# A block of gated linear attention and stick-breaking attention on eight cores: x by feature chunk, row norm after the products, scans by decay chunk

## The chip, the cores and the metric

The kernel runs as one launch on the 8 cores of one Trainium2 chip. Each core has a matrix engine (TensorE, PE in the profile, with its weight loads as PEld), a vector engine (VectorE, DVE), an activation engine (ScalarE, ACT), GpSimd (POOL), and a queue engine (SyncE, SP) that here issues DMA transfers. The metric is the device time of the slowest core in microseconds. No data passes between cores.

## The reference

One layer over 1024 frames of 1024 features, float32, cut to what the change touches:

```python
h = rmsnorm(x, g_mix)                    # x / sqrt(mean(x*x) + 1e-6) * g_mix, row by row
z = h @ w_in                             # columns: q_a k_a v_a lr_a gate_a | q_b k_b v_b gate_b | m_a m_b
log_a = log_sigmoid(lr_a @ w_alpha + b_alpha) / 16          # lr_a: 16 columns
# gla_mixer, 4 heads of 128 keys, chunks of 64 frames
b = cumsum(log_a)                        # inside each chunk of 64 frames
qd, kd = q_ * exp(b), k_ * exp(-b);  qi, ki = q_ * exp(-b), k_ * exp(b)
attn = where(causal, qd @ kd.T, qi @ ki.T)                  # plus the state of earlier chunks
# stick_breaking, 8 heads of 128
z = q_b @ k_b.T * 128 ** -0.5
log_1m = where(s < t, log_sigmoid(-z), 0)
w = where(s < t, exp(log_sigmoid(z) + sum of log_1m behind s), 0);  o_b = w @ v_b
merged = sigmoid(m_a) * (rmsnorm(o_a) * silu(gate_a) @ w_out_gla) + sigmoid(m_b) * (o_b * silu(gate_b) @ w_out_sb)
x = x + merged @ w_out;  x = x + sigmoid(rmsnorm(x) @ w_ple_gate) * (p @ w_ple);  return rmsnorm(x)
```

## The kernel before

**Tiling.** Core c owns frames c, c+8, ...: 16 of each block of 128 rows, 128 in all. For them it computes everything up to the output; keys, decay gates and low rank it computes for all 1024 frames. Products of float32 precision are made of two parts: HIGH (the operand rounded to the engine's fp32r format, by ScalarE, line 1077) and LOW (operand minus HIGH, by VectorE, line 605), and each product is three passes, high by high, high by low and low by high (`PASSES`). The weights come as 512 KB pieces, in the order of the list that `stream` fills: four pieces `qa` (queries of the GLA heads), four `ka` (a head's keys each), eight `qb` (stick-breaking queries), then the first gate `ga` and the transposed key weights `wkt` in turn, then `gb`, `ma`, `wvb`, `wva`, `mb` and the output weights. A piece lands in a buffer `RAW`; `take_slots` rotates 5 of them, with further ones (`MORE_RAWS`) where memory is free, and drops a buffer from the rotation behind the pieces listed in `once`. A piece is issued by SP once TensorE has used the piece that held its buffer.

**Start.** Eight blocks of 128 rows of x land one behind the other (`xin`). ScalarE squares each with a row sum (line 1102) and makes 1/rms from it; VectorE (line 622) or GpSimd (line 657) multiplies rows by the gain, and the row norm comes in there, or in a diagonal that VectorE makes (line 1475). TensorE turns each block (lines 677 and 755), and ScalarE and VectorE split the result into `HT`, which holds the turned, normed x of all frames; `hTo` holds the same for the core's own frames. `low_rank` multiplies with 16 columns of w_in.

**GLA heads.** For head h TensorE makes `gate_logits(h)` (y, line 775) and `keys(h)` (48 products of 512 columns, three per slice of 128 features, line 819). ScalarE makes log sigmoid pieces from y (`gate_logs`, three passes), VectorE the sums of decay (`sums`: one pass, line 1532, then one scan over all 1024 columns, line 1535, with a row `newchunk` that is 0 at the start of a chunk), ScalarE the exponentials (`decays`, lines 1200 to 1207) and VectorE the products in `gla_head`: `enb` and `eb` (keys), `qd` and `qi` (own queries, from `qaT`), `ke` (key ends), `Qs` (queries of later blocks). TensorE then takes 15 score steps per head (`score_step`: 8 on the diagonal, 7 off it), set between key slices and behind pieces of `qb`. VectorE copies the diagonal ones through masks into `AT` (`take_diag`, lines 1613 and 1615), ScalarE the others (`take_off`). VectorE's low parts stand between these in program order (`low_pieces`).

**Queries and scores of the second branch.** `qb` (line 716) gives its queries; these are turned, `key_query` multiplies them with `wkt` head by head (`QP`, line 860), beside pieces of `ga` (line 891). The scores z (line 929) are then made for one block of keys at a time, from block 7 down to block 0 (8 blocks of columns for g = 7, so 1024, then 128 fewer each), in two PSUM buffers by turns. For each g ScalarE makes four passes (lines 1306 to 1315), VectorE a scan (line 1653) and a subtraction (line 1655), ScalarE an exp; TensorE turns the weights (line 677), and both split them into `WT`. The value loop multiplies `WT` with normed x by slices of 128 features, and that with the value weights, with `gb` and `ma` beside it. The tail holds the output products.

The order on each engine is the order of the code, and the waits are semaphores that `is_full`, `is_taken` and `may_fill` count. A PSUM result is filled, taken and filled again. Lines for the start's loads:

```python
for b in range(NB):
    sy.dma_start(xin[:, b, :], x[b * P:(b + 1) * P, :]).then_inc(x_in[b], 16)
```

and for the sums:

```python
v.scalar_tensor_tensor(out=Y[i], in0=at(("y", h)), scalar=0.0, in1=ytmp[i], op0=ALU.min, op1=ALU.subtract)
v.tensor_tensor_scan(Y[i][:, :], newchunk[:, :], Y[i][:, :], 0.0, ALU.mult, ALU.add).then_inc(gla_done, 1)
```

## Time and profile before

| | us |
|---|---|
| median of 3 runs | 428.83 |
| lowest, highest | 427.54, 428.91 |
| the profiled execution | 426.66 |
| its span, on core 4, the slowest | 424.8 |
| spans of the cores | 421.2 to 424.8 |
| TensorE busy | 388.7 |
| VectorE busy | 244.7 |
| ScalarE busy | 230.5 |
| GpSimd busy | 37.1 |

The profiled execution took 426.66 us; its span of 424.8 us runs from the first to the last record of the slowest core, so 1.9 us lie around it. All times of rows are microseconds from the start of that span. A view by time shows for each engine one row per instruction or run of equal instructions; in brackets stands the idle time ahead of it and what ended it. The chain of waits is one path of work from the last instruction back to the first, at each step through what released it. The clock is TensorE's granted clock; the cores' means are 0.987 to 0.995 of full speed.

### The profile page before, as it was taken

What the parts mean: (1) busy time and instruction counts of PE and PEld (TensorE: products, weight loads), DVE (VectorE), ACT (ScalarE), POOL (GpSimd) and SP (SyncE); (2) the same over time, 40 slices, a digit from 0 to 9 for tenths busy, and PEclk for the clock granted to TensorE, in tenths of its full rate; (3) what the DMA queues carried; (4) which work ended last, traced back from release to release, by engine and by line L of the source; (5) the groups of instructions that cost most, each with busy time, mean ns of one, the idle gap of its engine ahead of it and who ended that gap; (6) DMA issues with size and microseconds to landing.
All of it is one profiled execution on the core that took longest, in us unless ns stands there. A gap on an engine that the chain in (4) does not pass through costs nothing.

```text
span 424.8 us, 6500 instructions; the slowest of 8 cores (421.2 to 424.8 us)
## 1 busy us (share of the span) xinstructions
PE 388.7 (92%) x2238; PEld 338.7 (80%) x2238; DVE 244.7 (58%) x304; ACT 230.5 (54%) x361; POOL 37.1 (9%) x25
## 2 busy tenths in 40 slices
PE   0699999999999999999999999999999997977982
PEld 0676888888889878998988988989999986755771
DVE  2488596675927613557555394412224479777984
ACT  2798747335626604578664263323135596646674
POOL 4574000000000010000001010100110000000000
PEclk9999999999999999999999999999999998999997
DMA  7992611304668960004216565740468799999801
GB/s 171 331 239 77 173 49 39 111 2 133 197 198 230 319 166 0 2 4 147 59 41 177 204 214 157 253 135 14 148 176 307 234 230 299 268 300 303 251 13 49
DMA packets 38675, 68.17 MB, mean 160 GB/s; under 512 B 5298, under 2 KB 18098, under 8 KB 38644
## 3 DMA queue, kind: packets, MB, share of 16 engines
q1 hardware_dynamic: 38356, 67.51, 54.0%
q8 instruction: 18, 0.29, 0.3%
q10 hardware_dynamic: 288, 0.26, 0.2%
q14 instruction: 13, 0.11, 0.1%
HBM read 67.24 MB, written 0.52 MB: 160 GB/s over the span
## 4 chain that ended last, share of the span: by engine, by line
PE 76%; DMA 9%; DVE 5%; ACT 5%; issue 4%; SPq 1%; ACTq 0%; DVEq 0%
PE psT L959 12%; PE psC L693 7%; PE psT L970 7%; PE psA L929 7%; PE psA L819 6%; PE psB L819 5%; PE psB L929 5%; PE psB L716 5%; PE psB L980 3%; DMA xin<-in_x 3%; PE psA L991 3%; DMA RAW<-in_w_out_gla 2%; DMA RAW<-in_w_ple_gate 2%; DVE LOW L605 2%; PE psC L891 2%
## 5 line engine op out<-in xcount | busy, mean ns | idle before, releaser
L605 DVE TENSOR_TENSOR LOW<-RAW,HIGH 128x1024 fp32r<-128x1024 f32 x73 | 87.3, 1232 | 19.8 <-ACT HIGH L1077 19.2
L1077 ACT ACTIVATE HIGH<-RAW 128x1024 fp32r<-128x1024 f32 x74 | 75.1, 1055 | 23.0 <-DMA RAW<-in_w_in 6.0
L959 PE MATMUL psT<-WT,hnh 128*128 128x512 f32 (+1 forms) x192 | 50.0, 347 | 0.0
L657 POOL TENSOR_TENSOR hnf<-hnf,small 128x1024 f32<-128x1024 f32 x8 | 15.2, 1897 | 265.2 <-DMA hnf<-in_x 265.2
L959 PEld LDWEIGHTS psT<-WT,hnh 128*128 128x128 f32 x192 | 34.0, 189 | 4.5
L959 PE MATMUL psT<-WT,hnl 128*128 128x512 f32 (+1 forms) x96 | 33.3, 347 | 0.0
L1452 DVE TENSOR_TENSOR ahl<-psT,ahh 128x512 fp32r<-128x512 f32 x8 | 5.5, 692 | 45.5 <-ACT ahh L1077 45.5
L929 PE MATMUL psA<-HT,QP 128*128 128x512 f32 (+1 forms) x144 | 29.4, 358 | 0.9 <-DVE QP L1452 0.9
L1653 DVE TENSOR_TENSOR_SCAN T<-T,T 128x1024 f32<-128x1024 f32 (+7 forms) x8 | 11.1, 1387 | 32.5 <-ACT T L1311 32.5
L693 PE MATMUL psC<-HIGH,hTo 128*128 128x512 f32 x96 | 28.8, 399 | 0.5 <-DVE LOW L605 0.5
L929 PEld LDWEIGHTS psA<-HT,QP 128*128 128x128 f32 x144 | 23.9, 189 | 5.0 <-issue 1.3
L929 PE MATMUL psB<-HT,QP 128*128 128x384 f32 (+2 forms) x144 | 25.5, 331 | 0.0
L929 PEld LDWEIGHTS psB<-HT,QP 128*128 128x128 f32 x144 | 22.9, 189 | 1.0
L819 PE MATMUL psA<-HT,HIGH 128*128 128x512 f32 x64 | 21.5, 417 | 0.0
L819 PE MATMUL psB<-HT,HIGH 128*128 128x512 f32 x64 | 21.0, 408 | 0.0
L970 PE MATMUL psT<-ATl,hnh 128*128 128x256 f32 (+2 forms) x64 | 20.3, 317 | 0.0
L970 PE MATMUL psT<-ATh,hnh 128*128 128x256 f32 (+2 forms) x64 | 20.3, 317 | 0.0
L970 PE MATMUL psT<-ATh,hnl 128*128 128x256 f32 (+2 forms) x64 | 20.2, 316 | 0.0
L693 PEld LDWEIGHTS psC<-HIGH,hTo 128*128 128x128 f32 x96 | 17.1, 188 | 3.8 <-issue 0.7
L959 PEld LDWEIGHTS psT<-WT,hnl 128*128 128x128 f32 x96 | 18.1, 188 | 2.0
L1077 ACT ACTIVATE ahh<-psT 128x512 fp32r<-128x512 f32 x8 | 4.8, 594 | 27.4 <-PE psT L970 27.4
L1681 DVE TENSOR_SCALAR wh<-psT,gain 128x512 f32<-128x512 f32 x8 | 6.0, 748 | 18.2 <-PE psT L959 18.2
(238 smaller groups left out, 883.2 us busy)
## 6 DMA issues: line engine op xcount, KB each, us to landing
RAW<-in_w_in SPq DMA_DIRECT2D x64, 512.0 KB, 6.5
xin<-in_x SPq DMA_DIRECT2D x8, 512.0 KB, 11.9
RAW<-in_wk_t SPq DMA_DIRECT2D x8, 512.0 KB, 4.9
hnf<-in_x SPq DMA_DIRECT2D x8, 512.0 KB, 6.4
RAW<-in_w_out_sb SPq DMA_DIRECT2D x8, 512.0 KB, 7.9
RAW<-in_w_out_gla SPq DMA_DIRECT2D x8, 512.0 KB, 9.6
RAW<-in_w_out SPq DMA_DIRECT2D x8, 512.0 KB, 8.3
RAW<-in_w_ple_gate SPq DMA_DIRECT2D x8, 512.0 KB, 7.9
```

The lines of the kernel that those rows point to most:

```text
L605: ins_of(LOW[raw_slot[n]][:, :], raw(n)[:, :], HIGH[high_slot[n]][:, :].bitcast(F32), ALU.subtract).then_inc(w_low[on_pool(n)], 1)
L657: g.tensor_tensor(hnf[k % 2][:, :, :], hnf[k % 2][:, :, :], rs, ALU.mult).then_inc(hn_scaled, 1)
L693: mm = t.matmul(out_, lhs[:, a, k, :], weight(n, b, o + c * BANK, BANK), start=k == 0 and (a, b) == PASSES[0], stop=k == slices - 1 and (a ...
L716: mm = t.matmul(part_of(part)[:, :], lhs[:, a, k, :], weight(n, b, j * BANK + c0 - c * BANK, width), start=k == 0 and (a, b) == PASSES[0], ...
L819: mm = t.matmul(at(("k", h))[:, half * BANK:(half + 1) * BANK], weight(n, a, k * P, P), HT[:, 4 * half:4 * half + 4, b, k, :], start=k == ...
L929: mm = t.matmul(z_of(g, max(g + 1, 2))[:, j * P:e * P], QP[:, g, a, k, :], HT[:, j:e, b, k, :], start=k == 0 and (a, b) == PASSES[0], stop ...
L959: mm = t.matmul(at((name, k))[:, (g - 4 * half) * P:BANK], h_, WT[:, g:4 * half + 4, j, b, :], start=j == 0 and (a, b) == PASSES[0], stop= ...
L970: mm = t.matmul(at(("ah", k))[:, c:w], h_, (ATl if b == LO else ATh)[:, j * w + c:(j + 1) * w], start=j == 0 and (a, b) == PASSES[0], stop ...
L980: mm = t.matmul(at("o_b")[:, h * P:(h + 1) * P], wh[k % 2][:, h, :], raw(n)[:, h * P:(h + 1) * P], start=k == 0 and h % 4 == 0, stop=k == ...
L991: mm = t.matmul(at("o_a")[:, h * DV:(h + 1) * DV], (ahl if a == LO else ahh)[k % 2][:, h, :], weight(n, b, h * DV, DV), start=k == 0 and h ...
L1077: return s.activation(out_, in_, ACT.Copy, scale=scale)
L1653: v.tensor_tensor_scan(y[:, ::-1], a[:, ::-1], y[:, ::-1], 0.0, ALU.add, ALU.add).then_inc(cum, 1)
```

## The change

- x is handed over transposed, by chunk of 128 features, and so are the core's own rows (`x_own_t`); the low-rank columns, the gains and w_alpha with b_alpha come packed as inputs of their own. Two loads of single gains per partition go.
- As a chunk lands ScalarE writes its high part, times the gain, into `HT`, VectorE its low part; ScalarE squares it, VectorE adds the squares into `ssum`. TensorE multiplies chunk by chunk: 4 low-rank products and 6 of key head 0. Transposes, diagonals and GpSimd's share go. `HT` holds x times gain, without the row norm.
- Row norm: a matrix of ones times `ssum` gives each column's sum on all partitions (`ss`), ScalarE makes `norm` from it. VectorE multiplies the low rank (`lrn`), each head's keys (`scale_keys`, into `ke128`) and each z, in PSUM, ahead of ScalarE's first pass, by it. `column_sums` (8 products of one column) gives GpSimd's scale of the values; own rows get `own_rstd` as a scale where their results are taken.
- `sums(h)` is 16 scans of 64 columns that add both inputs; ScalarE makes a fourth pass per head (a Relu of -y); `newchunk` goes.
- Order: the first two `ka` pieces come ahead of `qa`; the scores of head h move one head later; low parts of `qb` and high parts of `qb` and `ga` stand at other places; `RAW` has 14 slots of which 9 are extra, and two high slots more.

```diff
-    MORE_RAWS = [(piece_of["qb", 3], ("k", 0)), (piece_of["qb", 4], ("k", 0)), (piece_of["qb", 5], None), ...
+    MORE_RAWS = [(piece_of["qa", 2], None), (piece_of["qa", 3], None), (piece_of["qb", 3], "ss"), (piece_of["qb", 4], "ss"),
+                 (piece_of["qb", 5], "cum"), (piece_of["gb", 5], ("w", 7, 1)), (piece_of["gb", 6], ("w", 6, 1)),
...
-                                                (("qb", 3), ("qb", 4), ("ple", 0), ("ple", 1)))
+                                                (("qa", 2), ("qa", 3), ("qb", 3), ("qb", 4), ("qb", 5), ("ple", 0), ("ple", 1)))
...
+            for k in range(KD):
+                sy.dma_start(xt[k][:, :], x_t[k * P:(k + 1) * P, :]).then_inc(x_in[k], 16)
+                if k == 0:
+                    load(0)
...
+                    is_split(piece_of["ka", 0])
+                for half in range(2):
+                    mm = key_products(0, half, k)
...
+            for c in range(0, T, BANK):
+                mm = t.matmul(at("ss")[:, c:c + BANK], ones[:, :], ssum[:, c:c + BANK], start=True, stop=True)
+            fills(mm, "ss")
+            keys(1)
...
-                        if h >= 1 and half == 1 and k >= KD - HERE:
-                            score_step(h - 1, k - KD + HERE)
+                        if h >= 2 and half == 1 and k >= KD - HERE:
+                            score_step(h - 2, k - KD + HERE)
...
-            LATE_SCORES = {i: [(GH - 2, range(HERE + 3 * i, HERE + 3 * i + 3))] for i in range(3)}
...
+            LATE_SCORES = {i: (GH - 3, range(HERE + 3 * i, HERE + 3 * i + 3)) for i in range(3)}
+            LATE_SCORES |= {i: (GH - 2, range(3 * (i - 3), 3 * (i - 2))) for i in range(3, KD)}
...
+                frees(s.activation(Y[i][:, :], at(("y", h))[:, :], ACT.Relu, scale=-1.0), ("y", h))
...
+            def x_add(k):
+                dve.wait_ge(x_sq, k + 1)
+                if k >= 2:
+                    dve.wait_ge(x_sum, k - 1)
+                v.tensor_tensor(ssum[:, :], ssum[:, :], sq[k % 2][:, :], ALU.add).then_inc(x_sum, 1)
...
-                v.tensor_tensor_scan(Y[i][:, :], newchunk[:, :], Y[i][:, :], 0.0, ALU.mult, ALU.add).then_inc(
-                    gla_done, 1)
+                for c in range(0, T, CHUNK):
+                    ins = v.tensor_tensor_scan(Y[i][:, c:c + CHUNK], Y[i][:, c:c + CHUNK], ytmp[i][:, c:c + CHUNK],
+                                               0.0, ALU.add, ALU.add)
+                ins.then_inc(gla_done, 1)
...
+                frees(v.tensor_tensor(ke128[h % 2][:, :], at(("k", h))[:, :], norm[:, :], ALU.mult), ("k", h))
...
+                    is_full(dve, ("z", g))
+                    v.tensor_tensor(z, z, norm[:, 0:w], ALU.mult).then_inc(z_norm, 1)
                     dve.wait_ge(z_relu, i + 1)
```

On VectorE, around the products of GLA head 3, the kernel before has these rows (LOW_68 to LOW_70 are the pieces 3 to 5 of `qb`, LOW_64 piece 6):

```order
L1570 TENSOR_TENSOR enb_105<-psA,enb_105 128x1024
L1571 TENSOR_TENSOR eb_103<-psA,eb_103 128x1024
L1576 TENSOR_TENSOR qd_128<-qaT,qd_128 128x8x16
L1577 TENSOR_TENSOR qi_130<-qaT,qi_130 128x128
L1579 TENSOR_TENSOR qd_128<-qd_128,e0s_111 128x8x8
L605 TENSOR_TENSOR LOW_68<-RAW_54,HIGH_80 128x1024
L605 TENSOR_TENSOR LOW_69<-RAW_55,HIGH_77 128x1024
L1585 TENSOR_TENSOR ke_107<-enb_105,to_end_113 128x1024
L605 TENSOR_TENSOR LOW_70<-RAW_56,HIGH_78 128x1024
L1597 TENSOR_TENSOR Qs_109<-qd_128,span_117 128x3x7x8 x2
L1597 TENSOR_TENSOR Qs_109<-qd_128,span_117 128x4x4x8 x2
L605 TENSOR_TENSOR LOW_64<-RAW_50,HIGH_79 128x1024
```

The same place in the changed kernel, from the new scaling of head 3's keys on (LOW_75 is piece 3 of `qb`, LOW_76 piece 4, LOW_77 piece 5):

```order
L1532 TENSOR_TENSOR enb_126<-ke_128,enb_126 128x1024
L1533 TENSOR_TENSOR eb_124<-ke_128,eb_124 128x1024
L1540 TENSOR_TENSOR qd_149<-qaT,qd_149 128x8x16
L1541 TENSOR_TENSOR qi_151<-qaT,qi_151 128x128
L1543 TENSOR_TENSOR qd_149<-qd_149,e0s_132 128x8x8
L594 TENSOR_TENSOR LOW_75<-RAW_56,HIGH_88 128x1024
L1551 TENSOR_TENSOR ke_128<-enb_126,to_end_134 128x1024
L594 TENSOR_TENSOR LOW_76<-RAW_57,HIGH_89 128x1024
L1563 TENSOR_TENSOR Qs_130<-qd_149,span_138 128x3x7x8 x2
L1563 TENSOR_TENSOR Qs_130<-qd_149,span_138 128x4x4x8 x2
L594 TENSOR_TENSOR LOW_77<-RAW_58,HIGH_90 128x1024
L1579 COPY_PREDICATED AT<-cst,psT 128x8x16 x2
```

The low part of piece 3 still stands behind head 3's queries, the three are one place further apart, and diagonal copies now stand ahead of piece 6.

On SP, the ring of `RAW` buffers, from the second piece of `ga` (128x1024 of in_w_in) on; before:

```order
L539 DMA RAW_53<-in_w_in 128x1024
L539 DMA RAW_49<-in_w_in 128x1024
L539 DMA RAW_56<-in_wk_t 128x1024
L539 DMA RAW_50<-in_wk_t 128x1024
L539 DMA RAW_51<-in_w_in 128x1024
L539 DMA RAW_52<-in_wk_t 128x1024
L539 DMA RAW_53<-in_wk_t 128x1024
L539 DMA RAW_49<-in_w_in 128x1024
L539 DMA RAW_56<-in_wk_t 128x1024
L539 DMA RAW_50<-in_wk_t 128x1024
L539 DMA RAW_51<-in_w_in 128x1024
```

and in the changed kernel:

```order
L521 DMA RAW_51<-in_w_in 128x1024
L521 DMA RAW_52<-in_w_in 128x1024
L521 DMA RAW_53<-in_wk_t 128x1024
L521 DMA RAW_49<-in_wk_t 128x1024
L521 DMA RAW_50<-in_w_in 128x1024
L521 DMA RAW_51<-in_wk_t 128x1024
L521 DMA RAW_52<-in_wk_t 128x1024
L521 DMA RAW_53<-in_w_in 128x1024
L521 DMA RAW_49<-in_wk_t 128x1024
L521 DMA RAW_50<-in_wk_t 128x1024
L521 DMA RAW_51<-in_w_in 128x1024
```

A buffer came back after six pieces before (RAW_56 to RAW_56), and comes back after five now (RAW_53 to RAW_53).

On VectorE in the stage of the scores z, with g = 4 (640 columns) and the start of g = 3; before:

```order
L605 TENSOR_TENSOR LOW_66<-RAW_52,HIGH_79 128x1024
L1653 SCALAR_TENSOR_TENSOR T_4_144<-T_4_136,T_4_144 128x640
L1655 TENSOR_TENSOR T_4_144<-psB,T_4_144 128x640
L1452 TENSOR_TENSOR WT<-psT,WT 128x4x128
L1452 TENSOR_TENSOR WT<-psT,WT 128x3x128
L1661 MEMSET WT 128x256
L605 TENSOR_TENSOR LOW_67<-RAW_53,HIGH_80 128x1024
L1653 SCALAR_TENSOR_TENSOR T_3_143<-T_3_135,T_3_143 128x512
```

and in the changed kernel:

```order
L594 TENSOR_TENSOR LOW_72<-RAW_53,HIGH_87 128x1024
L1623 TENSOR_TENSOR psB<-psB,norm 128x640
L1626 SCALAR_TENSOR_TENSOR T_4_165<-T_4_157,T_4_165 128x640
L1628 TENSOR_TENSOR T_4_165<-psB,T_4_165 128x640
L1428 TENSOR_TENSOR WT<-psT,WT 128x4x128
L1428 TENSOR_TENSOR WT<-psT,WT 128x3x128
L1634 MEMSET WT 128x256
L594 TENSOR_TENSOR LOW_68<-RAW_49,HIGH_88 128x1024
L1623 TENSOR_TENSOR psA<-psA,norm 128x512
```

Ahead of each scan now stands a multiplication of z in its PSUM buffer by the norm, for which ScalarE's first pass waits.

## Rows read from the trace of the kernel before

**Rows 1.** The page: busy time, share of the span, instructions, by engine.

```profile
PE 388.7 (92%) x2238; PEld 338.7 (80%) x2238; DVE 244.7 (58%) x304; ACT 230.5 (54%) x361; POOL 37.1 (9%) x25
```

**Rows 2.** Chain of waits, in order of time: start, duration, what, how many instructions.

```profile
44.77 8.16 PE psB L819 x36
...
68.41 0.79 PE psA L819 x3
69.55 0.79 PE psA L819 x3
...
103.62 1.47 PE psB L716 x6
...
119.87 0.48 PE psT L677 x4
...
127.45 1.79 PE psA L860 x16
...
139.24 6.21 DMA RAW<-in_w_in
...
150.62 6.40 PE psA L929 x27
...
200.36 0.74 PE psT L677 x5
```

**Rows 3.** Timeline, ScalarE, x lands: start, duration, line, form, idle before.

```profile
11.45 1.06 ACT L1102 ACTIVATE junk<-xin 128x1024 f32<-128x1024 f32 x1 [2.77 <-DMA xin<-in_x]
...
16.77 1.06 ACT L1102 ACTIVATE junk<-xin 128x1024 f32<-128x1024 f32 x1 [0.33 <-DMA xin<-in_x]
```

**Rows 4.** Timeline, VectorE, first blocks of x.

```profile
19.21 1.27 DVE L622 SCALAR_TENSOR_TENSOR xin<-xin,small,gmix 128x1024 f32<-128x1024 f32 x1
20.41 1.21 DVE L1452 TENSOR_TENSOR HT<-psA,HT 128x1024 fp32r<-128x1024 f32 x1
```

**Rows 5.** Timeline, ScalarE, gate passes, turned queries, last decay of head 3.

```profile
53.92 1.01 ACT L1189 ACTIVATE ytmp<-psC 128x1024 f32<-128x1024 f32 x1
...
57.15 0.58 ACT L1077 ACTIVATE qaT<-psT 128x512 f32<-128x512 f32 x1
...
99.17 0.44 ACT L1207 ACTIVATE qi<-Y 128x128 f32 x1
```

**Rows 6.** Timeline, VectorE, products of head 2 and sums of head 3.

```profile
87.22 1.22 DVE L1570 TENSOR_TENSOR enb<-psB,enb 128x1024 f32<-128x1024 f32 x1 [4.85 <-PE psB L819]
...
92.06 0.70 DVE L1613 COPY_PREDICATED AT<-cst,psT 128x128 f32<-128x128 uint32 x2
...
94.32 2.29 DVE L1535 TENSOR_TENSOR_SCAN Y<-newchunk,Y 128x1024 f32<-128x1024 f32 x1
...
97.72 0.26 DVE L1559 TENSOR_TENSOR_SCAN span<-step,cst 128x49 f32<-128x49 f32 x1
```

**Rows 7.** Windows: from:to, length, busy PE, PEld, DVE, ACT, POOL, PEclk, DMA, GB/s.

```profile
356.00:358.00 2.00, 0.23 (x2) 0.00 (x0) 2.00 (x2) 1.06 (x1) 0.00 (x0) 1.00 0.93 224
360.00:362.00 2.00, 2.00 (x6) 1.59 (x5) 2.00 (x3) 1.29 (x2) 0.00 (x0) 0.50 0.93 327
```

**Rows 8.** Timeline, ScalarE, first pass over z for g = 7, 4, 3.

```profile
162.15 1.03 ACT L1306 ACTIVATE T<-psA 128x1024 f32<-128x1024 f32 x1 [13.56 <-PE psA L929]
...
188.69 0.70 ACT L1306 ACTIVATE T<-psB 128x640 f32<-128x640 f32 x1 [1.91 <-PE psB L929]
...
195.17 0.60 ACT L1306 ACTIVATE T<-psA 128x512 f32<-128x512 f32 x1 [0.27 <-PE psA L929]
```

**Rows 9.** Timeline, VectorE, scan and subtraction for g = 4, then a low part.

```profile
191.54 1.49 DVE L1653 TENSOR_TENSOR_SCAN T<-T,T 128x640 f32<-128x640 f32 x1 [2.27 <-ACT T L1311]
193.13 0.83 DVE L1655 TENSOR_TENSOR T<-psB,T 128x640 f32<-128x640 f32 x1
...
195.21 1.16 DVE L605 TENSOR_TENSOR LOW<-RAW,HIGH 128x1024 fp32r<-128x1024 f32 x1
```

**Rows 10.** Windows: a stretch of the tail, columns as in rows 7.

```profile
381.00:394.00 13.00, 8.87 (x39) 6.74 (x40) 10.26 (x11) 8.98 (x12) 0.00 (x0) 1.00 0.98 295
```

555 lines of the change are left out of this document (262 added, 293 removed).

## The prediction

> **What bounds the kernel now.** Read first the page's busy line, then the chain of waits in order of time, then the timeline of each engine where the change touches it. The page gives TensorE 92% of the span and VectorE 58% [rows 1]. The chain sits on TensorE from 44.77 us, and with small exceptions until the last weights, where the DMA engines are full instead [rows 2, 10]. So an edit pays only if TensorE gets its next operand earlier, and costs if VectorE or ScalarE hand it over later. The first 38 us are different: x lands every 1.8 us (block 1 at 11.4, block 4 at 16.7) [rows 3], and is then squared, scaled, turned on TensorE and split before the first projection. That start is what the change shortens. All sums are made on the profiled execution: 426.66 us with a span of 424.8; the median of the runs shown is 2.2 us above it.
>
> **1. x by landed chunk.** Transposes, diagonals and GpSimd's gains vanish; TensorE multiplies chunk k as soon as its two parts exist. The landing of seven more chunks behind x0 and the first key piece ends near 22 us by the pace of [rows 3], the key piece (512 B runs) costing perhaps one chunk's time more. Per chunk VectorE now makes a low part (scalar_tensor_tensor, 1.20 us from start to start) and a sum of squares (a tensor_tensor: 1.21 busy [rows 4], with a little overlap 1.16), so 2.36 against 1.8 for the landing: VectorE is the bound. From about 13.1 us (x1's high part) 1.2 + 6 x 2.36 gives the last low part at 28.1. TensorE's eight products of chunk 7 behind its low part (0.227 each, as 36 in 8.16 us [rows 2]) end at 30; the last sum comes at 30.2. The two float32 products with ones cost 4 x 0.224 each (8 products of 128 columns take 1.79 us [rows 2]): 32.1. That is 12.7 us before key head 0 even starts in the kernel before. Then key head 1 (48 x 0.227 = 10.9), logits 0.5, column sums (not in the trace; 0.5 to 2.5, I take 1.6), queries and logits 1 (24 + 2 products of about 0.23 each = 6.1) end at 51.2. The row norm, the scaled low rank and its split (about 5.3 us on ScalarE and VectorE) lie beside key head 1's first half (5.4 us): no cost, up to 1 us if that cover fails.
>
> **2. The GLA heads turn from TensorE-bound to VectorE-bound.** Before, VectorE waits 4.85 us for a head's keys [rows 6]. Now the keys come early, and it has more to do. At 51.2 ScalarE copies qna, does four passes over y1, then copies qaT (three passes and the copy take 53.92 to 57.73 before [rows 5]; the fourth is 0.95 more): 56.3 us; VectorE needs qaT for head 0's queries, which come ahead of head 1's sums. From there VectorE's own row is the clock. Per head: sums 16 x p; to the end of the span scan 1.2; two key products, queries, key ends and later queries 4.84 (87.22 to 92.06 [rows 6]); the diagonal copies 0.95; the new scaling of keys 1.13; one or two low parts 1.13 each. For p: the scan of 49 elements lasts 0.26, that of 1024 2.29 [rows 6], so 2.1 ns per element and 0.16 fixed, of which a following instruction hides about half, as elsewhere on VectorE: p = 0.21, 3.4 us per head. Removed are the long scan and a minimum of 1.2, 3.7 with their wait. Bounds: 16 x 0.29 = 4.6 (no overlap) and 16 x 0.14 = 2.2 (elements only), so -1.5 to +0.9 per head.
>
> The Trainium skill, VectorE: DVE Perf Modes, section on the TRN2 errata, says that every small VectorE operation from SBUF pays a fixed latency and advises tiles of 512 elements or more. It speaks against 16 scans; by its fixed term of about 150 cycles, unhidden, they would take some 4.6 us per head (an estimate) and the sum would be 436 instead of 432.8.
>
> Written out from 56.3: head 0's rest 2.7, low part 1.1, sums(1) ends 63.4; ScalarE's six decays, 3.0 from the end of the scan at 96.6 to 99.6 [rows 5, 6], and a high part stand before the next low part: sums(2) ends 77.8, sums(3) 91.3 (before 96.6 [rows 6]). TensorE meanwhile does key heads 2 and 3 (10.9 each, with 15 score steps and logits some 14 to 16.5) and is through with the keys at 83.1 against 103.6 before [rows 2]; pieces 0 to 2 of qb take it to 90. Piece 3 of qb waits for its low part, which stands behind head 3's queries on VectorE: 91.6 + 2.3 + 3.4 + 1.1 = 98.0. **TensorE stands 8 us there.** Then five pieces (1.47 each [rows 2]) with three score steps each (0.46 for one on the diagonal, as three key products stand 1.14 apart with one between and 0.68 without [rows 2]; 0.2 for the others), piece 6 waiting 2 us because the mask copy of head 2 stands ahead of its low part: with the hand-overs 112.3 against 119.87. ScalarE now holds the first gate's high parts behind take_off of head 2, whose scores end only with the last qb piece: 3.1 us more; and one head's diagonal steps (6 x 0.46) moved into the first gate pieces. Key-query products start at 125.7 against 127.45: of 20 us won, 1.7 are left. The 8 us stand also lets the clock fall: after a stretch with 0.23 us busy of 2 TensorE was granted 0.50, the 1.2 GHz level, and made 6 products in 2 us, where 0.227 each is usual [rows 7]. Some 3.5 us at that level cost 1.6. Sum at this point: -0.1 (125.7 + 1.6 against 127.45).
>
> **3. The weight ring.** qb's piece 5 no longer hands its buffer on, so that first gate and wkt pieces rotate through 5 buffers and not 6. Before, the last gate piece is issued when head 4's product ends (139.24) and lands 6.21 us later; QP of heads 6 and 7 stands behind its high part, and the scores begin 5.2 us after landing, at 150.62 [rows 2]. With 5 buffers it waits for head 5's product, 1.8 us later (one step of 1.79). Lower bound 0 (the stage then runs at TensorE's pace), upper 3.5 (gate piece 4 also late). I take 1.8. Scores begin at 152.3: +1.7.
>
> **4. Norm on the scores.** VectorE multiplies each z in PSUM before ScalarE may start, and it does so in its own order. Before, ScalarE starts with z, while VectorE still finishes the row before [rows 8, 9]. For g = 4 the step was: ScalarE from 188.69 to the scan at 191.54, then VectorE to 196.4. A multiplication of 640 columns costs what the subtraction of 640 does, 0.83 [rows 9]. Now 0.8 + 2.9 + 4.8 = 8.6 us stand in series on VectorE, while TensorE needs about 6.5 for the next z and its transposes. For g = 7, 6, 5, 4 that makes, in proportion to the columns, 10.1 + 10.2 + 9.6 + 8.6 = 38.5. From 162.15, where z 7 was taken, VectorE reaches g = 3 at 200.6 on the clock of before, where ScalarE took it at 195.17 [rows 8]. Buffer B comes free for g = 2 about 2.3 late, and the transposes of g = 4's weights, at 200.36 before [rows 2], wait for the exp behind g = 3: 204.3. Later rows are short. Cost 4.3; bounds 0 (all hidden) and 6.0, the sum of the eight multiplications (4608 columns at 1.2 us per 1024, and a start each).
>
> **5. Value loop and tail.** In the value loop the chain has no stand of TensorE; nothing changes. In the tail loads set the pace: 8.87 of 13 us busy with the DMA engines at 0.98 [rows 10]. Two more buffers in the ring let loads go two pieces earlier, but their burst is held by w0 of slice 7 as before. I take -2.0, bounds 0 and -4 (two pieces of 0.5 MB at this stage's 295 GB/s, 1.8 each).
>
> **Sum.** +1.7 + 4.3 - 2.0 = +4.0: span 428.8, run 430.7, and 428.83 + 4.0 = **432.8 us** as a median.
>
> **Rivals.** A, the start survives: VectorE's list is shorter than I write it, or piece 3 of qb is not waited for. TensorE's work alone would bring the key-query products to 112; with half of the stands (7 us) gone, and the ring and the score stage as above, -6: 423; with half of the score stage's 4.3 hidden too, 420.5. For it: 0.21 per scan may be high, and VectorE had 4 us free per head. Against it: the wait for qaT and the order on VectorE, which are in the program. Chance 0.29. B, near nothing: score stage costs half of 4.3 and the ring nothing, 429; chance 0.13. C, my forecast, slower: 432.8, chance 0.46. D, slower still, one mechanism: the scans do not overlap at all and each pays its 0.29; heads 1, 2 and 3 are 1.3 longer each and the low part of qb's piece 3 comes near 102: 436.7, and up to 438 with the clock. It decides from 0.25 per scan on. Chance 0.12; the row of 49 elements, alone in its place, cannot exclude it. The rule of the Trainium skill named above asks for this one. That the transposed x does not help the start at all (landing bound) I hold for excluded: now the queries end and key head 0 begins at 44.77, so the first projection begins near 38.7 (6.1 earlier), against 22 for the landing.
>
> **How the numbers follow.** The likeliest case gives 432.8. Its own range is 429.5 to 437; the 8 in 10 need most of A, so 420.5 to 438. About 0.3% (1.3 us) is what a measurement of this kernel can tell from no change. Faster: A, 0.29. Within 0.3%: B, 0.13. Slower: C and D, 0.58.
>
> **What would show it.** Right: the first score products of the GLA heads near 59 us, TensorE idle 5 to 10 us before qb's fourth piece with VectorE's low part as releaser, the 1.2 GHz level behind it; the first z product near 150 to 153; VectorE without idle time, save for ScalarE's chain, between the first z and the fifth; turned weights of g = 4 about 6 us later than before. Wrong: z starting before 146, or a score stage as long as before (49.7 us from the first z product, 150.62, to g = 4's turned weights at 200.36).

## The result, and the profile after

The changed kernel takes **458.31 us** (median; lowest 456.05) against 428.83: a ratio of 1.065, 95% interval 1.061 to 1.069. I had forecast 432.8 and a range up to 438. The sign is right, the size is off by 25.5 us.

The profiled execution took 456.5 us with a span of 454.9 on core 1. The page of the kernel after, busy time by engine and the granted clock in 40 slices of 11.4 us (9 is 90% of full speed or more):

```profile
PE 397.3 (87%) x2146; PEld 340.9 (75%) x2146; DVE 258.2 (57%) x377; ACT 233.7 (51%) x356; POOL 25.6 (6%) x19
...
PEclk9999999985585999999969999999999999999997
```

TensorE has 8.6 us more busy time than before [rows 1] though it runs 92 instructions fewer, and the clock row shows where: slices 9 to 13, from 91 to 148 us. The chain of waits after, to be read against [rows 2] (start, duration, what):

```profile
1.99 9.78 DMA ple_gain<-in_gains
...
51.00 2.80 PE psT L664 x12
...
57.13 0.70 ACT qna L1048
...
89.47 1.47 PE psB L687 x6
...
103.07 1.21 DVE LOW L594
104.42 2.90 PE psB L687 x6
109.69 2.75 PE psB L687 x6
114.81 2.75 PE psB L687 x6
120.13 1.22 DVE LOW L594
...
148.14 1.79 PE psA L831 x16
...
154.96 4.85 DMA RAW<-in_w_in
...
171.84 6.37 PE psA L900 x27
...
212.14 1.13 DVE LOW L594
213.28 0.75 DVE psB L1623
...
229.40 1.30 PE psT L648 x5
```

The keys are done at 89.47 where they were done at 103.62. But six products of a qb piece (L687), 1.47 us before, now take 2.75 to 2.90; the key-query products (L831) start at 148.14 instead of 127.45, the scores (L900) at 171.84 instead of 150.62, and the turned weights of g = 4 at 229.40 instead of 200.36.

The stages, read off each core's timeline by the first product of each kind; the medians of eight cores, and the range where it is wide. The rows below the first two are the runs of the next section. "qb" is qb's first product, "qb end" the end of its last, "kq" the first key-query product, "z" the first score product, "w4" the turning of the weights of g = 4.

| kernel | qb at | qb to qb end | to kq | to z | to w4 | to the end |
|---|---|---|---|---|---|---|
| before | 102.8 | 15.6 | 8.2 | 23.2 | 49.8 | 223.2 |
| after | 89.2 | 34.3 (30.5 to 37.8) | 20.9 | 24.8 | 57.4 | 225.1 |
| stand_before | 104.3 | 26.5 | 8.2 | 23.7 | 49.9 | 224.6 |
| stand_steps | 104.5 | 34.9 (31.8 to 36.7) | 7.1 | 23.9 | 50.1 | 224.7 |
| fill_after | 91.0 | 31.9 | 14.5 | 25.1 | 57.5 | 225.4 |
| no_z_norm | 90.8 | 35.8 | 21.6 | 25.3 | 49.7 | 224.8 |
| parts_early | 90.9 | 22.5 | 11.4 (to 16.8) | 25.9 | 57.1 | 225.0 |
| norm_ahead | 88.8 | 34.3 | 21.0 | 24.3 | 54.7 | 225.4 |
| gain_wait | 86.2 | 34.5 | 21.2 | 24.3 | 57.5 | 224.4 |
| steps_block | 88.8 | 32.7 | 10.1 | 25.0 | 56.6 | 225.3 |
| parts_gain_norm | 86.3 | 21.1 | 11.4 | 24.7 | 54.7 | 225.8 |
| combined | 88.1 | 21.1 | 11.3 | 25.8 | 54.7 | 225.9 |
| ring5_before | 105.3 | 15.6 | 8.2 | 26.4 | 49.7 | 228.0 |
| combined3 | 87.0 | 18.9 | 16.8 (12.0 to 18.5) | 25.3 | 51.4 | 224.4 |
| combined4 | 87.8 | 18.9 | 13.6 (to 15.6) | 24.9 | 51.5 | 223.4 |

The medians of the ends are 28.7 us apart. 13.6 are won ahead of qb's first product, 31.9 lost from there to the key-query products (55.7 against 23.8), and 1.6, 7.6 and 1.9 behind (medians of stages, so the sum is 0.7 off). In some executions of gain_wait, norm_ahead, steps_block and parts_gain_norm pairs of cores ran at a granted clock of 0.81 (in the last two runs' traces for the first 180 us) and ended some 15 to 20 us behind the others, so these four are compared by stages and not by their times (medians 466.3, 468.2, 458.0 and 448.2), the last two over the four cores without it.

What TensorE does at the stand, in the timeline of core 1 after:

```profile
95.36 0.73 PE L733 MATMUL psT<-Qs,ke 128*128 128x48 f32 x6
104.42 0.76 PE L687 MATMUL psB<-HIGH,hTo 128*128 128x512 f32 x1 [8.32 <-DVE LOW L594]
...
109.53 0.77 PE L687 MATMUL psB<-HIGH,hTo 128*128 128x512 f32 x1
...
121.48 0.77 PE L687 MATMUL psB<-HIGH,hTo 128*128 128x512 f32 x1 [1.81 <-DVE LOW L594]
...
129.50 0.63 PE L648 MATMUL psT<-cst,qnb 128*128 128x128 f32 x4 [1.85 <-ACT qnb L1048]
131.76 0.47 PE L862 MATMUL psC<-HIGH,hTo 128*128 128x512 f32 x1 [1.63 <-DVE LOW L594]
```

It stands 8.32 us for VectorE's low part, as forecast. What had been forecast wrongly is what follows. Windows of core 1, with the columns of [rows 7]:

```profile
100.00:104.00 4.00, 0.00 (x0) 0.00 (x0) 3.76 (x6) 3.62 (x6) 0.00 (x0) 0.50 0.01 2
108.00:112.00 4.00, 4.00 (x14) 3.52 (x15) 0.57 (x1) 0.47 (x1) 0.00 (x0) 0.50 0.00 0
112.00:116.00 4.00, 4.00 (x17) 3.69 (x16) 0.00 (x0) 0.00 (x0) 0.00 (x0) 0.50 0.00 0
...
132.00:136.00 4.00, 4.00 (x19) 3.71 (x18) 1.86 (x2) 1.13 (x2) 0.00 (x0) 0.55 0.00 0
...
140.00:144.00 4.00, 4.00 (x17) 3.71 (x16) 0.82 (x3) 0.00 (x0) 0.00 (x0) 0.50 0.32 119
```

TensorE is full in all of these windows but the first and has the 1.2 GHz level there (0.50, once 0.55): 14 to 19 instructions in 4 us. In both stretches wide products (512 columns) alternate with narrow ones (24 and 16 columns at first), three score steps behind each six products of qb and one between single products of the gate pieces. In the kernel before, no window around its qb and gate pieces has less than 1.00:

```profile
110.00:120.00 10.00, 10.00 (x60) 8.70 (x60) 7.13 (x12) 5.66 (x13) 0.00 (x0) 1.00 0.66 210
120.00:130.00 10.00, 10.00 (x73) 9.17 (x72) 2.73 (x5) 4.56 (x13) 0.00 (x0) 1.00 0.67 193
```

There, too, score steps alternate with wide products behind some qb pieces and in the gate pieces, without any stand ahead. And the level does not stay down equally long on every core of the changed kernel. Core 3 runs the same products as core 1 behind the same stand:

```profile
104.00:108.00 4.00, 4.00 (x25) 3.54 (x23) 2.22 (x6) 1.06 (x1) 0.00 (x0) 0.84 0.00 0
108.00:112.00 4.00, 3.72 (x27) 3.29 (x26) 0.37 (x2) 0.00 (x0) 0.00 (x0) 1.00 0.00 0
```

From qb's first product to the key-query products, core 1 divides so:

```profile
89.30:148.00 58.70, 45.08 (x191) 39.64 (x191) 24.06 (x53) 15.91 (x38) 0.00 (x0) 0.65 0.25 73
104.40:125.60 21.20, 19.36 (x65) 16.83 (x66) 7.25 (x12) 1.06 (x1) 0.00 (x0) 0.50 0.02 2
132.40:146.00 13.60, 13.60 (x52) 12.35 (x52) 2.28 (x5) 0.73 (x1) 0.00 (x0) 0.50 0.16 47
```

TensorE is idle for 13.6 of the 58.7 us (the four stands of the timeline: 8.32, 1.81, 1.85 and 1.63), and works for 33.0 us at the 1.2 GHz level. As six products take 2.75 us there instead of 1.47, the low level costs 15.4 us (an estimate from these rows).

### The profile page after: what moved, and what is told of

Its sections match the earlier page's. It is cut to its first block, busy times and chain, and to the rows that moved or that the text cites. A ratio compares the mean times of both kernels' runs of the same rounds, so it can differ in the third digit from the quotient of the medians.

```text
span 454.9 us, 6341 instructions; the slowest of 8 cores (444.3 to 454.9 us)
## 1 busy us (share of the span) xinstructions
PE 397.3 (87%) x2146; PEld 340.9 (75%) x2146; DVE 258.2 (57%) x377; ACT 233.7 (51%) x356; POOL 25.6 (6%) x19
## 4 chain that ended last, share of the span: by engine, by line
PE 67%; ACT 11%; DVE 10%; issue 7%; DMA 3%; ACTq 1%; DVEq 0%; SPq 0%
PE psT L930 12%; PE psC L664 7%; PE psT L941 7%; PE psB L687 6%; PE psB L742 5%; DVE LOW L594 4%; PE psA L742 4%; ACT HIGH L1048 4%; PE psA L900 3%; PE psB L951 3%; PE psC L862 3%; PE psA L962 3%; PE psT L723 2%; DMA ple_gain<-in_gains 2%; PE psT L785 2%
## 5 line engine op out<-in xcount | busy, mean ns | idle before, releaser
L594 DVE TENSOR_TENSOR LOW<-RAW,HIGH 128x1024 fp32r<-128x1024 f32 x74 | 87.5, 1218 | 23.7 <-ACT HIGH L1048 23.7
L628 POOL TENSOR_TENSOR hnf<-hnf,small 128x1024 f32<-128x1024 f32 x8 | 16.4, 2046 | 269.8 <-DMA hnf<-in_x 269.8
L900 PE MATMUL psA<-HT,QP 128*128 128x512 f32 (+1 forms) x144 | 30.1, 364 | 0.9 <-DVE QP L1428 0.9
L900 PEld LDWEIGHTS psA<-HT,QP 128*128 128x128 f32 x144 | 24.6, 196 | 5.1 <-issue 1.3
L900 PE MATMUL psB<-HT,QP 128*128 128x384 f32 (+2 forms) x144 | 25.5, 330 | 0.0
L1048 ACT ACTIVATE AT<-psT 128x112 f32<-128x112 f32 (+6 forms) x28 | 3.7, 248 | 41.9 <-PE psT L733 41.9
L1626 DVE TENSOR_TENSOR_SCAN T<-T,T 128x1024 f32<-128x1024 f32 (+7 forms) x8 | 12.6, 1571 | 21.9 <-ACT T L1285 21.9
L687 PE MATMUL psB<-HIGH,hTo 128*128 128x512 f32 x32 | 15.9, 543 | 10.1 <-DVE LOW L594 10.1
L900 PEld LDWEIGHTS psB<-HT,QP 128*128 128x128 f32 x144 | 22.9, 189 | 1.0
L785 PE MATMUL psT<-HT,wlr 128*32 128x512 f32 x32 | 10.2, 442 | 13.6 <-ACT HT L1048 13.2
```

The lines of the kernel that those rows point to most:

```text
L594: ins_of(LOW[raw_slot[n]][:, :], raw(n)[:, :], HIGH[high_slot[n]][:, :].bitcast(F32), ALU.subtract).then_inc(w_low, 1)
L628: g.tensor_tensor(hnf[k % 2][:, :, :], hnf[k % 2][:, :, :], rs, ALU.mult).then_inc(hn_scaled, 1)
L687: mm = t.matmul(part_of(part)[:, :], lhs[:, a, k, :], weight(n, b, j * BANK + c0 - c * BANK, width), start=k == 0 and (a, b) == PASSES[0], ...
L785: mm = t.matmul(at(("lr", half))[0:2 * RANK, :], wlr[:, k, :, :].rearrange("p a r -> p (a r)"), HT[:, 4 * half:4 * half + 4, b, k, :], sta ...
L900: mm = t.matmul(z_of(g, max(g + 1, 2))[:, j * P:e * P], QP[:, g, a, k, :], HT[:, j:e, b, k, :], start=k == 0 and (a, b) == PASSES[0], stop ...
L1048: return s.activation(out_, in_, ACT.Copy, scale=scale)
```

## The experiments

Theory 1: a stand brings the clock down, and the low clock is the loss. Rival: the order on VectorE and ScalarE holds TensorE, whatever its clock. Theory 3 came out of the first four runs (stand_before, fill_after, parts_early, no_z_norm): the stand brings the level down, and score steps that alternate with wide products keep it there. For it and for the causes of other terms the later runs were made.

**stand_before**: a stand put into the kernel before.

```diff
+            is_full(pool, ("off", GH - 2))
+            for j in range(8):
+                g.tensor_scalar(walp_raw[:, :], walp_raw[:, :], 1.0, 1.0, ALU.mult, ALU.mult).then_inc(stood, 1)
+                pool.wait_ge(stood, j + 1)
...
             for i in range(KD):
+                if i == 3:
+                    pe.wait_ge(stood, 8)
                 half_piece("qb", i, hTo)
```

> The kernel before with one stand of TensorE put in: ahead of the fourth piece of qb it waits for eight GpSimd passes over the dead w_alpha tile, about 1 us each, that start when the sixth to last score step of head 2 is done. Nothing else changes. Theory 1 (the clock): the stand S (6 to 10 us) is followed by a long stretch at the 1.2 GHz level, and the time rises by S plus 8 to 16 us, 445 to 455 us. Rival (only the stand): the time rises by S less what later waits absorb, 434 to 438 us, with the granted clock back at once.

Measured: 442.8 us beside 432.0 for the kernel before on that chip, ratio 1.023 (1.017 to 1.029). The passes start behind head 2's last score step, and not behind the sixth to last. Timeline of TensorE on core 3, then windows there:

```profile
122.35 0.76 PE L721 MATMUL psB<-HIGH,hTo 128*128 128x512 f32 x1 [8.77 <-POOL walp_raw L656]
...
125.41 0.40 PE L721 MATMUL psB<-LOW,hTo 128*128 128x512 f32 x1
```

```profile
115.00:120.00 5.00, 0.00 (x0) 0.00 (x0) 1.96 (x5) 0.00 (x0) 4.22 (x6) 0.51 0.24 88
120.00:125.00 5.00, 2.65 (x6) 2.15 (x7) 0.00 (x0) 0.00 (x0) 1.78 (x3) 0.50 0.00 0
125.00:130.00 5.00, 5.00 (x26) 4.23 (x25) 2.50 (x3) 4.23 (x11) 0.00 (x0) 0.97 0.17 37
```

A stand of 8.77 us costs 10.9 (26.5 less 15.6): the level is back 3 us behind it on this core and within 6.2 us on the others, where pieces 3 to 5 of qb stand in a row. **Both theories miss**: the stand costs itself and about 2 us, close to the 1.6 that I had forecast. So the price in the changed kernel is not that of such a stand alone.

**fill_after**: TensorE kept busy in the stands of the changed kernel.

```diff
+                if i == 3:
+                    fill(32)      # products hTo x HT into the bank that "ga" overwrites later
                 half_piece("qb", i, hTo)
...
+            fill(8)
             is_taken(pe, ("qb", 0))
             transpose_half("qbT", 0, qnb)
+            fill(8)
```

> The changed kernel with TensorE kept busy in its stands: 32 products whose result is overwritten ahead of qb's fourth piece (7.3 us at full clock), 8 and 8 around the turning of the first half of the queries. No wait is removed. Theory 1 (the clock): 15.7 us of the loss between 97 and 148 us is the 1.2 GHz level (busy time in the windows times what the clock lacks), so 442 to 448 us. Rival (the order on VectorE and ScalarE holds TensorE there at any clock): within 3 us of 458.

Measured: 449.3 us, ratio 1.037 (1.033 to 1.042); after_again, the changed kernel on another chip beside a before of the same 432 us, stands at 462.5, ratio 1.071 (1.067 to 1.074), see below. No wait is removed and the time falls by some 13 us; 9.2 of them are in the stretch that was edited (46.5 from qb to kq against 55.7), the rest is not explained. **The low clock is a cost of its own**: the rival, no change, is out. The time lies just above the 442 to 448 expected, and 9.2 us is well under the 15.7 that I had put on the low level. Behind the filled stand the same wide and narrow products alternate, and the level does not stay down. Windows of core 4:

```profile
105.00:110.00 5.00, 4.20 (x24) 3.40 (x22) 5.00 (x12) 2.31 (x3) 0.00 (x0) 0.88 0.00 0
110.00:115.00 5.00, 5.00 (x34) 4.47 (x34) 1.16 (x2) 0.00 (x0) 0.00 (x0) 1.00 0.01 3
```

So alternation without a stand ahead of it does not bring the level down here.

**parts_early**: only the order of splitting. On ScalarE:

```diff
-            take_off(1)
-            high_parts("qb", 3)
+            high_parts("qb", 4)
+            take_off(1)
...
-            take_off(GH - 2)
             take_queries(0)
             high_parts("ga", 1)
+            take_off(GH - 2)
```

and on VectorE the low part of qb's piece 3 ahead of `sums(3)`, those of 4 to 7 spread through head 3's products.

> The changed kernel with only the order of splitting changed: high parts of qb's pieces 3 and 4 ahead of ScalarE's copy of head 1's scores, their low parts ahead of head 3's sums and products, the later ones between them, the copy of the first half of the queries and the first gate's high parts ahead of the copy of head 2's scores. Theory (my forecast's step: piece 3's low part behind head 3's queries makes the stand): the stand of 8 us goes, and with it the low clock; 8 + 16 us less 2 for longer waits elsewhere, 434 to 440 us. Rival (VectorE's sum of work is the bound, wherever the pieces stand): the low parts push head 3's products back by 5 us and the time stays above 450.

Measured: 438.5 us, ratio 1.015 (1.008 to 1.021), 5 points of the 6.5 gone. From qb to kq it takes 33.9 us instead of 55.7, and TensorE is idle for 2.6 us in it instead of 13.6. This confirms that the order made the stands; the run moves high parts and a copy on ScalarE as well, so it does not single out the low part, which the timeline above does.

**no_z_norm**: the multiplication of z left out.

```diff
-                    act.wait_ge(z_norm, i + 1)
+                    is_full(act, ("z", g))
...
-                    is_full(dve, ("z", g))
-                    v.tensor_tensor(z, z, norm[:, 0:w], ALU.mult).then_inc(z_norm, 1)
```

> The changed kernel without the multiplication of the scores z by the row norm (left out; the scores lack the norm); ScalarE starts when z is there. Theory (the multiplication in series on VectorE makes the score stage longer): from the first z product to the turned weights of g = 4 it takes 57.6 us now and took 49.7 before; it returns to 50, the time to 450. Rival (the longer stage has another cause, the later start among the loads): 57 us stay, 458.

Measured: 453.5 us, ratio 1.049 (1.046 to 1.053), where 450 was expected; z to w4 is 49.7 on all cores, against 57.4. The rival is out: the multiplication costs 7.7 us where it stands, nearly twice my 4.3.

**norm_ahead**: the same work in another place, directly behind the subtraction of the row before.

```diff
+                if i + 1 < NB:
+                    scale_z(i + 1)
                 if i >= 2:
                     e = GROUPS[i - 2]
```

> The changed kernel with one edit: the multiplication of the next z by the norm stands directly behind the subtraction of the row before. The work is the same, only its place in VectorE's order. Theory (my forecast's: the multiplication stands in series behind VectorE's own row): the stage from the first z product to the turned weights of g = 4 shrinks from 57.6 us toward the 49.7 of before, by 4 to 7 us, 452 to 455 us. Rival (what costs is VectorE's added work, wherever it stands): 57 us stay.

Measured: z to w4 54.7 on all cores, 2.7 won where 4 to 7 were expected. Its later form with the multiplication one place further on (combined3) gives 51.4. So the place is worth 6.0 of the 7.7 us; whether the last 1.7 are the work itself or still its place, no run tells.

**gain_wait**: x's first chunk no longer waits for the second row of gains. After, ScalarE's first row is

```profile
11.91 1.15 ACT L1048 ACTIVATE HT<-xt,gain 128x1024 fp32r<-128x1024 f32 x1 [7.01 <-DMA ple_gain<-in_gains]
```

```diff
-            act.dma_start(ple_gain[:, :], gains[:, KD:2 * KD]).then_inc(gains_in, 16)
+            act.dma_start(ple_gain[:, :], gains[:, KD:2 * KD]).then_inc(ple_gain_in, 16)
...
-            act.wait_ge(gains_in, 32)
+            act.wait_ge(gains_in, 16)
```

> The changed kernel with one edit: ScalarE's and VectorE's first wait is for x's own gains (landed at 5.07 us) and not for both rows of gains (11.77 us). Theory: the first low part starts near 10 us instead of 13.2 and the last at 26 instead of 28.8; TensorE's chunk products then end near 32.5 instead of 35.3; VectorE's stretch behind them moves as much and the time falls by 3 us, 457. Rival (the landing of the later chunks or TensorE's own 2.3 us per chunk sets it): 460, less than 1 us.

Measured: qb's first product at 86.2 instead of 89.2 (88.8 in the two neighbours on the same chip), so 2.6 to 3.0 us for the 3 expected; what is left of them at the end can't be told, since the later stages spread by more.

**steps_block**: head 2's 15 score steps in a row behind piece 5, not three behind each of pieces 3 to 7.

```diff
-            LATE_SCORES |= {i: (GH - 2, range(3 * (i - 3), 3 * (i - 2))) for i in range(3, KD)}
+            LATE_SCORES |= {i: (GH - 2, range(SCORE_STEPS) if i == 5 else ()) for i in range(3, KD)}
```

> The changed kernel with one edit: head 2's 15 score steps, narrow products of 16 to 112 columns, three behind each of qb's pieces 3 to 7, stand all behind piece 5. The stand ahead of piece 3 stays. Theory 3 (the clock stays at 1.2 GHz behind the stand because narrow products alternate with the wide ones): 18 wide products in a row bring 2.4 GHz back within 3 to 4 us, as in stand_before, and the time falls by 5 to 8 us, 452 to 455. Rival (the low level lasts some 20 us here whatever TensorE does): within 2 us of 460.

Measured: qb to kq 42.8 us (42.2 to 42.8) against 55.7 (51.4 to 58.8). More than expected, and most of it behind qb's end (10.1 against 20.9): the off-diagonal scores are complete at piece 5, so ScalarE's copy of them no longer holds the first gate's high parts. That the stage ahead of it won only 1.6 says that this run alone does not prove theory 3. The windows speak for it and against it (core 5):

```profile
110.00:120.00 10.00, 10.00 (x52) 8.96 (x52) 5.07 (x7) 3.38 (x10) 0.00 (x0) 0.67 0.08 12
120.00:130.00 10.00, 10.00 (x70) 9.05 (x69) 2.41 (x5) 2.12 (x3) 0.00 (x0) 0.98 0.54 173
```

The level is back within 4.2 us behind the stand on the four cores, as in stand_before, but it falls once more where the 15 steps stand in a row (110 to 120), and the gate pieces, where single steps do alternate with wide products, have nearly the full clock (120 to 130).

**parts_gain_norm**: parts_early, gain_wait and norm_ahead together.

> Three edits on the changed kernel: the splitting order of parts_early; the first chunk of x waits only for its own gains and not for the second row of gains too (landed at 11.77 us, x's first chunk at 4.87); and each z is multiplied by the norm behind the subtraction of the row before, ahead of VectorE's splitting of older weights. Theory: 438.5 (parts_early) less 3 (start) less 5 (score stage): 430 us against 432 for the kernel before, z starting near 151 us. Rival (VectorE's sum of work and the low clock in the gate pieces keep it): 435 to 438.

Measured, on the four cores without the 0.81 level: ends at 422.1 to 425.5 us, where the cores of the kernel before end at 420.5 to 426.8 in a run beside it. Their stages: 32.5 from qb to kq, 54.7 from z to w4. On these cores the order and the one wait account for all of the loss; the next run has the time of the whole kernel.

**combined**: with ScalarE's copy of `qaT` ahead of head 1's gate passes.

```diff
+            is_full(act, "qaT")
+            frees(copy(qaT[:, :], at("qaT")[:, :]), "qaT")
             gate_logs(1)
-            is_full(act, "qaT")
-            frees(copy(qaT[:, :], at("qaT")[:, :]), "qaT")
```

> parts_gain_norm with one edit more: ScalarE copies the turned queries (qaT) ahead of head 1's gate passes, so that VectorE's products of head 0 no longer wait 5.3 us for them. Theory (VectorE's chain from qaT on is the clock of the GLA stage): qaT at 59 instead of 62 us, the stretch from qb's first product to the key-query products shrinks from 32.5 us to 30, and cores at full clock end 2 to 3 us earlier than in parts_gain_norm, at 420 to 423 us, under the kernel before. Rival (head 1's gate passes, now later, hold VectorE instead): 424 as before.

Measured: 432.7 us, ratio 1.004 (1.001 to 1.006), so all but 1 or 2 us of the loss is gone. qb to kq stays at 32.5 where 30 was expected: the rival holds. `qaT` comes 2 us earlier (56.4 for 58.5), but VectorE then waits 2.2 us for a high part that ScalarE makes behind the gate passes.

**stand_steps**: stand_before with head 3's diagonal steps behind pieces 3 to 5.

```diff
+            LATE_SCORES |= {3: [(GH - 1, range(0, 3))], 4: [(GH - 1, range(3, 6))], 5: [(GH - 1, range(6, 8))]}
```

> stand_before with one edit more: the eight diagonal score steps of head 3 (16 narrow products) stand three, three and two behind qb's pieces 3, 4 and 5, right behind the stand, instead of two each behind pieces 5 to 7 and two in the gate pieces. Theory 3 (narrow products between wide ones keep the clock down once a stand has brought it down): TensorE stays at 1.2 GHz well beyond 125 us, 5 us or more are added to stand_before, from qb's first product to the key-query products 40 us instead of 34 to 35. Rival (the clock returns at its own time): 34 to 35 us, as stand_before.

Measured: 452.1 us, 9.3 above stand_before (on another chip; the kernel before had 432.0 beside both); qb to kq 42.0 instead of 34.7. TensorE's timeline on core 5, then windows there:

```profile
120.72 0.77 PE L721 MATMUL psB<-HIGH,hTo 128*128 128x512 f32 x1 [8.77 <-POOL walp_raw L656]
...
125.72 0.59 PE L797 MATMUL psT<-qd,enb 128*128 128x24 f32 x2 [2.10 <-ACT AT L1083]
```

```profile
120.00:125.00 5.00, 2.90 (x6) 1.82 (x6) 0.12 (x1) 1.28 (x4) 0.47 (x1) 0.50 0.00 0
125.00:130.00 5.00, 4.28 (x16) 4.02 (x17) 1.10 (x1) 1.06 (x7) 0.00 (x0) 0.50 0.02 3
130.00:135.00 5.00, 5.00 (x19) 4.42 (x19) 1.23 (x1) 1.06 (x1) 0.00 (x0) 0.50 0.00 0
135.00:140.00 5.00, 5.00 (x25) 4.14 (x24) 1.23 (x1) 1.06 (x1) 0.00 (x0) 0.86 0.43 114
```

In stand_before the window from 125 to 130 has 0.97; here 125 to 135 stays at 0.50 with the engine nearly full. The wide products are the same; the score steps are eight instead of six and stand right behind the stand. **So the kernel before, with none of the change in it, shows a low level that lasts.** But the edit brought a second stand with it, on every core: head 3's first step waits 2.10 us for ScalarE's copy of head 2's scores, 2.3 us behind the first stand. Those 2.1 are part of the 7.3 us that the stage grew by, and that the second stand, and not the alternation, held the level down is a rival that this run leaves.

**after_again**: the changed kernel beside these.

> The changed kernel as it is, on the same chip as its neighbours here: 6 to 7% above the kernel before, with the stretch from qb's first product to the key-query products between 51 and 59 us from core to core.

Measured: 462.5 us, ratio 1.071; qb to kq 55.7 to 57.6.

**ring5_before**: the weight ring of five buffers in the kernel before.

```diff
-                                                (("qb", 3), ("qb", 4), ("ple", 0), ("ple", 1)))
+                                                (("qb", 3), ("qb", 4), ("qb", 5), ("ple", 0), ("ple", 1)))
```

> The kernel before with one edit: qb's piece 5 does not hand its buffer on, so gate and key weight pieces rotate through 5 buffers as in the changed kernel. My forecast's step: the last gate piece lands 1.8 us later, from the first key-query product to the first z 25 us instead of 23.3, and the time rises by 1.8 us. Rival: TensorE has slack there, 0.

Measured: 437.0 us, ratio 1.011 (1.009 to 1.014), 5.0 us. kq to z takes 26.4 instead of 23.2, and 3 to 5 us more go behind w4, where the ring stays short too; the changed kernel has more buffers again by then. The rival (slack) is out, and the price is nearly three times the 1.8 expected. A sixth buffer in the changed kernel was not tried: the memory that piece 5 has there becomes `QP`.

**combined3**: combined, with high and low parts of pieces 5 and 6 one place earlier, and

```diff
-                if i + 1 < NB:
-                    scale_z(i + 1)
                 if i >= 2:
...
                         low_turn(("w", e, r), WT[:, e, j0:j0 + n, LO, :], WT[:, e, j0:j0 + n, HI, :])
+                if i + 1 < NB:
+                    scale_z(i + 1)
```

> combined with two edits of order: the high parts of qb's pieces 5 and 6 and their low parts stand one place earlier, ahead of head 3's decays and products; and in the score stage the multiplication of the next z stands behind the low parts of the turned weights, ahead of the low part of the gate piece. Theory (the place of the multiplication and of what it waits for, not its work, is the rest of the cost): from the first z product to the turned weights of g = 4 it takes 51 to 52.5 us instead of 54.7, from qb's first product to the key-query products 31 to 32 instead of 33 to 34; in all 3 us less than combined, 429, under the kernel before. Rival (the work of the multiplication itself): 54.7 us stay and the time is 431 to 433.

Measured: **429.5 us** beside 430.9 for the kernel before, ratio 0.997 (0.995 to 0.998). z to w4 51.4, qb to its end 18.9. But five cores take 16.7 to 18.5 us from there to kq and three take 12, so that qb to kq is 35.8 in the median where 31 to 32 was expected. Windows of core 0, then of core 1:

```profile
110.00:125.00 15.00, 15.00 (x72) 13.69 (x72) 0.81 (x3) 2.35 (x9) 0.00 (x0) 0.62 0.29 86
```

```profile
110.00:125.00 15.00, 14.39 (x107) 13.26 (x106) 6.17 (x9) 6.14 (x18) 0.00 (x0) 1.00 0.52 152
```

Same code, no stand ahead of it but one of 0.61 us on either core: 72 instructions at 0.62 and 107 at 1.00. So here the level fell without a long stand, and on five of eight cores only.

**combined4**: head 3's steps in two rows instead of between single products.

```diff
-                first_gate_piece(i, range(steps_at[i], steps_at[i + 1]))
+                first_gate_piece(i)
+                for n_ in ((), range(NB), range(NB, SCORE_STEPS))[i]:
+                    score_step(GH - 1, n_)
```

> combined3 with one edit: head 3's 15 score steps no longer stand between the single products of the gate pieces 0 to 2; the eight diagonal ones stand in a row behind gate piece 1, the seven others behind gate piece 2. Theory 3 (alternation keeps or brings the clock down): all cores stay at 2.4 GHz there, from qb's last product to the key-query products 12 to 13 us on every core, and the slowest core gains 3 to 5 us, 425 to 427. Rival (the level comes from elsewhere, a late high part or the run of narrow products itself): 16 to 18 us stay on most cores and the time is 429 or more.

Measured: **427.1 us** beside 430.7, ratio 0.991 (0.987 to 0.994). Six cores take 13.6 us from qb's end to kq and two 15.6, where 12 to 13 on every core was expected; the stretch is more even but not at full clock (0.89 on most cores in 110 to 125, 0.66 and 0.67 on two). Theory 3 holds in direction; a row of narrow products is not free of it either. This version is faster than both kernels, by 0.9% against the one before, and all that sets it apart from the changed one is order and one wait.

What the runs leave of theory 3: behind a stand, the level stayed down for 3 to 21 us where narrow products alternate with wide ones (the changed kernel), and for 3 to 6 us where wide ones stand in a row (stand_before, steps_block). Alternation alone did not bring it down in the kernel before nor in fill_after, but on five cores of combined3 the level fell in it without a long stand. What decides between cores that run the same code stays open.

## Why the prediction was wrong

Its own steps, beside core 1 of the profiled execution (span 454.9, forecast 428.8: 26.1 us to explain). Three of its sums are 0.4 us off by their own terms (the last low part 28.5 and not 28.1, head 3's low part 98.4 and not 98.0, the score stage 3.9 and not 4.3), too little to matter here.

- **x by landed chunk: too early by 6.2.** Keys done at 89.3, forecast 83.1. I had VectorE as the bound and the last products of a chunk at 30; the products with ones start at 35.3. 3 us are the wait for both rows of gains, landed at 11.8 us (gain_wait), which the program showed and I did not price. The rest is TensorE's own list: 10 products a chunk are 2.3 us, as much as VectorE's 2.36, and it began late and at half pace (the first six products in 2.90 us, as at the 1.2 GHz level), so it never caught up: VectorE's last low part ends at 30.4, 4.9 us ahead of it. The step that failed: "VectorE is the bound".
- **VectorE's chain: right.** The sixteen scans take 3.0 us per head, forecast 3.4, bounds 2.2 and 4.6; head 3's low part ends 6.3 us behind my 98.0, as much as the late start. TensorE stands 8.32 us, forecast 8; in all it is idle for 13.6 us up to the key-query products, forecast 13.1 (8, 2 and 3.1). In the timeline of VectorE:

```profile
92.87 3.01 DVE L1496 TENSOR_TENSOR_SCAN Y<-Y,ytmp 128x64 f32<-128x64 f32 x16
...
103.06 1.22 DVE L594 TENSOR_TENSOR LOW<-RAW,HIGH 128x1024 fp32r<-128x1024 f32 x1
```

  By the rule of the Trainium skill that I had weighed (VectorE: DVE Perf Modes, section on the TRN2 errata), 16 operations would take some 4.6 us (an estimate from the page's fixed term of about 150 cycles); the trace has 3.01, 0.19 for a scan of 64 elements that follows another. The trace disagrees with that estimate, so rival D, which needed 0.25 per scan, was not it.
- **The clock behind the stand: the step that failed.** "Some 3.5 us at that level cost 1.6." That price holds in the kernel before (10.9 us for a stand of 8.8) and not here: from qb to kq I had 44.2 us and core 1 took 58.7, 14.5 more. The stands are 0.5 of that. The low level is nearly all the rest: 33.0 us of work at it cost 15.4 us where I had 1.6. My row of the low level [rows 7] showed what a product costs there, and that one fall was over by 362 us; nothing in it says that the next will last as short:

```profile
358.00:360.00 2.00, 1.66 (x5) 1.35 (x6) 2.00 (x3) 0.83 (x1) 0.00 (x0) 0.65 1.08 357
362.00:364.00 2.00, 2.00 (x10) 1.60 (x9) 0.73 (x1) 0.00 (x0) 0.00 (x0) 1.00 0.87 282
```

  The change had itself moved score steps between the wide products (three behind each qb piece, head 3's 15 in the gate pieces), and I priced them by their duration alone. The clock had risen again when TensorE stood for 1.85 and 1.63 us at the turning of the queries, and right behind them it fell once more; that these short stands did it is likely, since the gate pieces have nearly the full clock in fill_after, which fills these stands, and in steps_block, which has none there; it was not tested by itself.
- **The ring: the number right, in part by luck.** kq to z 24.8 against 23.2, +1.6 for a forecast of 1.8. In the kernel before the same edit costs 3.2 us in this stage and 5.0 in all (ring5_before), so 1.8 was not the price of a buffer.
- **Norm on the scores: mechanism right, size off.** +7.6 where I had 4.3, above my upper bound of 6.0, which was the work of the multiplications. Only 1.7 is left in the best order tried; the other 6 are what stood in front of it. In the chain above, a low part of a gate piece (212.14) comes ahead of the multiplication (213.28), for which ScalarE waits: I had counted it among VectorE's work, but not that every one of ScalarE's four passes waits behind it too.
- **The tail: wrong sign.** 225.1 against 223.2, +1.9 where I had -2.0. No run settles it. ring5_before shows that this stretch answers to the number of buffers; combined4 has 223.4 with the changed kernel's buffers, no less than the 223.2 of the kernel before, so nothing shows the 2 us that I took for the extra ones.

The terms: 6.2 + 14.5 - 1.2 + 3.6 + 3.1 = 26.2 (the stage from kq to z came 1.2 under the forecast, the score stage 3.6 over, the end 3.1 over). Rival A had the sign wrong, B and D the place. Of what the profile of the changed kernel was to show, it shows idle TensorE ahead of qb's fourth piece, the 1.2 GHz level behind it and VectorE as the releaser. The first score products of the GLA heads come at 66.0 and not near 59, z at 172 and not in 150 to 153.

## What to carry to other kernels

A stand of the matrix engine is priced by what it runs next: in the same program 8.8 us cost 10.9 with wide products in a row behind them and some 18 with narrow products alternating, 2.1 of them a second stand. So when an edit creates a stand, look at the granted clock of the next 30 us of that engine, and not at the stand alone. Small products in a row instead of between large ones are worth a try (16.8 to 13.6 us in combined4), but are no cure. A multiplication put into a chain costs what stands ahead of it in its engine's order, here three quarters of the price; try its place before its engine.
